# Softmax reciprocals on VectorE, memory sums moved up, and the output projection by column halves, in a decoder layer on eight cores

### What is the reference?

```python
def reference(x, mem, rp_table, norm_mix, w_in, ...):
    h = rms_norm(x, norm_mix[l])
    proj = h @ w_in[l]                                   # x: (16, 2048, 1024), w_in: (1024, 3088)
    qa, ka, va, qg, kg, vg, glr, rg = jnp.split(proj, offsets, axis=-1)
    o_a = moba_attention(qa, ka, va, rp_table)           # 8 heads of 64, block-sparse, softmax
    log_a = jax.nn.log_sigmoid(glr @ w_gate_up[l] + b_gate[l]) / G_GATE_NORM
    o_g = gla_chunked(qg, kg, vg, log_a)                 # 4 heads, gated linear attention
    o_g = rms_norm(o_g, g_norm[l]).reshape(B, T, G_WIDTH) * jax.nn.silu(rg)
    x = x + jnp.concatenate([o_a, o_g], axis=-1) @ w_out[l]
    h = rms_norm(x, norm_xattn[l])
    m = rms_norm(mem, norm_mem[l])
    qx = (h @ w_xq[l]).reshape(B, T, X_HEADS, X_HEAD_DIM)
    kx, vx = jnp.split(m @ w_xkv[l], 2, axis=-1)         # 256 memory tokens, 4 heads of 256
    s = jnp.einsum('bthd,bmhd->bhtm', qx, kx) * (X_HEAD_DIM ** -0.5)
    p = jax.nn.softmax(s, axis=-1)
    x = x + jnp.einsum('bhtm,bmhd->bthd', p, vx).reshape(B, T, D_MODEL) @ w_xo[l]
    h = rms_norm(x, norm_mlp[l])
    x = x + jnp.square(jax.nn.relu(h @ w_up[l])) @ w_down[l]
    return rms_norm(x, norm_final)
```

### What was edited?

Both reciprocals of softmax sums, 64 of attention heads and 32 of memory heads, are made by one VectorE `reciprocal` in place of two ScalarE activations. The sums of the last memory head are put right behind those of the third, and the filler weight before the xo projection is regrouped. The output projection runs through all four tiles of its first column half, then through the second half, and its last two transposes move into the next projection (groups but the last). The stored bf16 copies of `w_in` and `w_out` are written at a later use, by one use and by two, so that these slabs are read as f32 that much longer. The load of the final gains is issued at another job.

```diff
-        at = row % 2 + (1 if name == "w_in" else 0)
+        at = row % 2 + (2 if name in ("w_in", "w_out") else 0)
         self.slabs.append((key, row if uses > at else -1, uses == at))
...
                 xs(h + 1)
-            else:
-                slot(2, 1)
-            P.add("xl", bank=P.pool(), frees=("xln.act",), h=h, **b)
-            slot(1, 1)
+            P.add("xl", bank=P.pool(), frees=("xr.dve",), h=h, **b)
+            slot(1 if h < 3 else 4, 1)
...
+    def op_columns(ws, ci):
+
+        b = dict(s=ci // NG, g=ci % NG)
+        for c in range(2):
+            for t in range(TT):
+                P.add("op", bank=P.pool(), frees=("op.dve",), w=ws[c], t=t, c=c, **b)
+                if c:
+                    if t >= 2:
+                        norm2(1, HC, t - 2)
+                    norm1("op", b["s"], b["g"], t)
...
-            for _ in residual("op", ws, ci, 1):
-                pass
-            waits = [3]
+            if i < ngrp:
+                op_columns(ws, ci)
+                waits = [None, 2, None, 3]
+            else:
+                for _ in residual("op", ws, ci, 1):
+                    pass
+                waits = [3]
...
-                        if j.t == 0 and j.c == 0:
+                        if j.n % 8 == 0:
...
-                elif j.kind == "ho":
-                    lo, oo = (64, 0) if j.h % 2 == 0 else (0, 64)
-                    e.wait_ge(S["pv.pe"], j.at)
-                    if j.n:
-                        e.wait_ge(S["ho.dve"], j.n)
-                    e.activation(rl[lo:lo + 64, :], bank[lo:lo + 64, :], AF.Ln).then_inc(S["hln.act"], 1)
-                    e.wait_ge(S["hln.act"], j.n + 1)
-                    e.activation(rl[oo:oo + 64, :], rl[lo:lo + 64, :], AF.Exp, scale=-1.0).then_inc(S["ho.act"], 1)
...
-                elif j.kind == "xl":
-                    e.wait_ge(S["xl.pe"], j.n + 1)
-                    if j.n:
-                        e.wait_ge(S["xp.dve"], 2 * j.n)
-                    e.activation(rlx[:, :], bank[:, :], AF.Ln).then_inc(S["xln.act"], 1)
-                    e.wait_ge(S["xln.act"], j.n + 1)
-                    e.activation(rlx[:, :], rlx[:, :], AF.Exp, scale=-1.0).then_inc(S["xl.act"], 1)
...
                 elif j.kind == "ho":
-                    oo = 0 if j.h % 2 == 0 else 64
-                    e.wait_ge(S["ho.act"], j.n + 1)
+                    lo, oo = (64, 0) if j.h % 2 == 0 else (0, 64)
+                    e.wait_ge(S["pv.pe"], j.at)
+                    if j.n:
+                        e.wait_ge(S["ho.dve"], j.n)
+                    e.reciprocal(rl[oo:oo + 64, :], bank[lo:lo + 64, :]).then_inc(S["hr.dve"], 1)
+                    e.wait_ge(S["hr.dve"], j.n + 1)
                     e.tensor_tensor(mixT[oo:oo + 64, j.h // 2, :], bank[oo:oo + 64, :], rl[oo:oo + 64, :],
                                     ALU.mult).then_inc(S["ho.dve"], 1)
...
                 elif j.kind == "xl":
-                    e.wait_ge(S["xl.act"], j.n + 1)
+                    e.wait_ge(S["xl.pe"], j.n + 1)
+                    if j.n:
+                        e.wait_ge(S["xp.dve"], 2 * j.n)
+                    e.reciprocal(rlx[:, :], bank[:, :]).then_inc(S["xr.dve"], 1)
+                    e.wait_ge(S["xr.dve"], j.n + 1)
                     for mt in range(2):
                         e.tensor_tensor(big[:, 2 * j.h + mt, :], PTx[:, (2 * j.n + mt) % 4, :], rlx[:, :],
                                         ALU.mult).then_inc(S["xp.dve"], 1)
...
-                elif j.kind == "rp" and j.n == 0:
-                    e.wait_ge(S["rp.pe"], 1)
+                elif j.kind == "lr" and j.n == 1:
+                    e.wait_ge(S["lr.pe"], 2)
                     e.dma_start(out=gfin[:], in_=gfin_d).then_inc(S["gfin"], 16)
```

More of the change, by code:

```diff
@@ L610, in build @@
                 "ssq.act lnv.act rstd.act qp.act kp.act vp.act gp.act vg.act lr.act ga.act sp.act rp.act mt.act "
-                "ex.act hln.act ho.act gb.act gk.act gd.act gln.act gr.act gs.act kx.act vx.act wk.act vw.act xs.act xln.act xl.act "
+                "ex.act gb.act gk.act gd.act gln.act gr.act gs.act kx.act vx.act wk.act vw.act xs.act "
                 "up.act fsq.act fln.act fr.act "
                 "const.dve t5c.dve start.dve xn.dve norm2.dve qp.dve kp.dve ks.dve gp.dve vg.dve gm.dve top.dve "
-                "gate.dve t5.dve ho.dve gq.dve gc.dve gr.dve gn.dve ge.dve gf.dve kx.dve vx.dve wk.dve vw.dve op.dve xp.dve xo.dve ones.dve up.dve "
+                "gate.dve t5.dve hr.dve ho.dve gq.dve gc.dve gr.dve gn.dve ge.dve gf.dve kx.dve vx.dve wk.dve vw.dve op.dve xr.dve xp.dve xo.dve ones.dve up.dve "
                 "dn.dve fin.dve "
```

### What did one profiled run look like?

How to read it: one execution, slowest core, us unless ns; L and a number is a source line. 1 busy time by engine, 2 the same in 40 slices (tenths; PEclk the granted TensorE clock), 3 DMA queues, 4 the chain that set the end, 5 groups by cost and what they waited for, 6 DMA issues and landing times.

```text
span 2230.6 us, 35995 instructions; the slowest of 8 cores (2214.4 to 2230.6 us)
## 1 busy us (share of the span) xinstructions
PE 2045.6 (92%) x10576; PEld 983.6 (44%) x10784; DVE 1112.1 (50%) x2103; ACT 1030.4 (46%) x2197; POOL 150.1 (7%) x247
## 2 busy tenths in 40 slices
PE   5877889989999999999899998999999999999898
PEld 2433344444444444444444444444454444444443
DVE  4465345553554635446366535556355544445434
ACT  3453254434555456554443444444555436554312
POOL 2000001000000000000000000000000000000000
PEclk9899999999999999999999999999999999999999
DMA  9879859998487632336234632336233352334343
GB/s 191 146 143 209 167 94 183 185 220 214 104 202 188 207 131 87 123 107 227 102 124 151 216 134 99 129 123 219 95 113 138 137 189 90 131 112 144 114 151 114
DMA packets 98243, 331.91 MB, mean 149 GB/s; under 512 B 7480, under 2 KB 57032, under 8 KB 70544
## 3 DMA queue, kind: packets, MB, share of 16 engines
q0 software_dynamic: 78544, 243.62, 42.8%
q1 hardware_dynamic: 19520, 85.98, 11.3%
HBM read 331.75 MB, written 50.33 MB: 171 GB/s over the span
## 4 chain that ended last, share of the span: by engine, by line
PE 73%; DMA 9%; DVE 6%; ACT 6%; issue 6%; ACTq 0%; SPq 0%; DVEq 0%; POOLq 0%
PE pbank L882 18%; PE pbank L874 17%; PE pbank L717 8%; PE pbank L755 4%; PE pbank L845 4%; PE pbank L853 4%; PE pbank L765 4%; PE pbank L866 4%; PE pbank L721 4%; DMA sb_wsl<-w_in 2%; DMA wcopy<-sb_VA 2%; PE pbank L711 2%; DMA sb_wsl<-w_up 1%; DVE sb_hAC L1081 1%; DMA sb_wsl<-w_out 1%
## 5 line engine op out<-in xcount | busy, mean ns | idle before, releaser
L953 ACT ACTIVATE sb_PT<-pbank 128x512 bf16<-128x512 f32 (+3 forms) x640 | 327.9, 534 | 418.1 <-DVE pbank L1135 337.0
L874 PE MATMUL pbank<-sb_hAC,sb_wsl 128*128 128x512 bf16 (+2 forms) x2077 | 447.7, 360 | 15.0 <-DVE sb_hAC L1081 6.6
L874 PEld LDWEIGHTS pbank<-sb_hAC,sb_wsl 128*128 128x128 bf16 x2112 | 196.7, 98 | 225.5 <-issue 22.9
L882 PE MATMUL pbank<-sb_wsl,sb_big 128*128 128x512 bf16 x1124 | 268.5, 381 | 11.3 <-DVE sb_big L1234 5.4
L1222 DVE SCALAR_TENSOR_TENSOR sb_x<-pbank,sb_stat,sb_x 128x512 f32<-128x512 f32 x256 | 191.2, 748 | 164.5 <-PE pbank L882 162.3
L1234 DVE TENSOR_TENSOR sb_big<-sb_rtmp 128x512 bf16<-128x512 bf16 x256 | 108.7, 425 | 302.6 <-ACT sb_rtmp L1026 302.2
L1026 ACT ACTIVATE sb_rtmp<-pbank 128x512 bf16<-128x512 f32 x256 | 152.1, 597 | 176.4 <-PE pbank L874 168.2
L755 PE MATMUL pbank<-sb_QTx,sb_KTx 73*128 73x512 bf16 (+3 forms) x640 | 224.4, 352 | 4.4 <-ACT sb_rlx L1019 1.5
L765 PE MATMUL pbank<-sb_PT,sb_VA 128*128 128x512 bf16 (+3 forms) x603 | 209.9, 350 | 10.8 <-ACT sb_PT L953 10.5
L882 PE MATMUL pbank<-sb_kmT,sb_big 128*128 128x512 bf16 x876 | 206.2, 380 | 1.2
L717 PE MATMUL pbank<-sb_hAC,sb_wsl 128*128 128x512 bf16 x781 | 183.4, 389 | 20.6 <-DMA sb_wsl<-w_in 17.5
(11 more groups left out here) (161 smaller groups left out, 2274.6 us busy)
## 6 DMA issues: line engine op xcount, KB each, us to landing
sb_wsl<-wcopy POOLq DMA_DIRECT2D x139, 1024.0 KB, 5.3
sb_kmT<-wcopy POOLq DMA_DIRECT2D x43, 1024.0 KB, 5.4
wcopy<-sb_wsl SPq DMA_DIRECT2D x18, 1024.0 KB, 8.0
out<-sb_x SPq DMA_DIRECT2D x32, 512.0 KB, 6.6
sb_x<-x SPq DMA_DIRECT2D x28, 512.0 KB, 9.1
sb_xt<-x SPq DMA_DIRECT2D x27, 512.0 KB, 6.0
sb_wsl<-w_in POOLq DMA_DIRECT2D x13, 1024.0 KB, 22.5
sb_wsl<-w_up POOLq DMA_DIRECT2D x12, 1024.0 KB, 16.3
```

Of the source, the lines that this page charges most:

```text
L874: i = e.matmul(bank[:, c0:c1], wk[:, k, cb * 128:(cb + 1) * 128], hAC[:, HC, k, c0:c1], start=k == 0, stop=k == 7)
L882: i = e.matmul(bank[:, :], big[:, k, tsl], wk[:, k, :], start=k == 0, stop=k == 7)
L953: e.activation(PT[:, j.n % 4, j.c:512], bank[:, j.c:512], AF.Exp).then_inc(S["ex.act"], 1)
```

### How long did it take before?

| | before |
|---|---|
| time, median of 3 runs | 2228.22 us (2227.87 to 2235.17) |
| profiled execution, its own time | 2232.19 us |
| its span, slowest core | 2230.6 us |
| spans of the 8 cores | 2214.4 to 2230.6 us |
| PE busy | 2045.6 us (92%) |
| VectorE (DVE) busy | 1112.1 us (50%) |
| ScalarE (ACT) busy | 1030.4 us (46%) |
| granted TensorE clock, mean | 0.977 of full speed |

### What was expected?

The prediction took TensorE to bound the kernel; +20 us memory attention, +20 us attention heads, 12 us back from the output projection, 8 us from a quieter ScalarE and nil for later copies gave +20 us: 2248 us, range 2205 to 2290.

### Faster or slower?

Run time went up by 6.3%.

| | before | after |
|---|---|---|
| time, median | 2228.37 us | 2369.39 us (2368.62 to 2374.37) |
| ratio to before | | 1.0632, 95% interval 1.061 to 1.0654 |
| span of the profiled execution, slowest core | 2230.6 us | 2367.1 us |
| granted TensorE clock of that core | 0.977 | 0.959 |

The changed kernel is slower by 6.3%, 141 us, outside the range given.

What follows compares the result with a forecast made beforehand.

Steps and rivals of the forecast that it cites:

- That TensorE bounds the kernel and that its waits are what counts: TensorE, busy for 92% of the span: only its waits can be won, and new ones lose time one for one.
- The price of a reciprocal: On VectorE: assumed as four passes, 2.8 us each, 265 us in all for 96 reciprocals over 512 columns.
- The attention heads: Other VectorE work queues behind each of 64 reciprocals; mostly absorbed, 0.3 us on each, 20 us added.
- The memory chain: Memory attention, third head's sums to xo projection: 8.4 us of VectorE work, about half covered; 20 us added.
- The output projection by halves and a quieter ScalarE give 20 us back: Less wait for the second w_out slab and some norm latency, 12 us together; a quieter ScalarE gives 8 us back.
- the later copies: Stored weight copies written later: more f32 reads but fewer early stores, put at nil.
- The rival of the prediction: Reciprocal costs one pass, 0.69 us: shorter chain, nothing queues, about 2211 us; chance of faster by over 0.5%: 0.39.

### Why was the prediction wrong?

The main cause: each of 96 VectorE reciprocals holds that engine's in-order queue for 3.355 us, and TensorE's stream depends on that queue every few microseconds by way of other work. With all reciprocals put back on ScalarE the kernel took 1.0056 times the time before, against 1.0632 for the change: 5.8 of the 6.3 points. With everything left in place and each reciprocal replaced by a 0.69 us copy (the division left out) it took 0.9861: it is the length of the instruction.

- That TensorE bounds the kernel and that its waits are what counts: right. Of the 133 us between the spans of the changed kernel and of the same with ScalarE's reciprocals, 100 us are TensorE idle, and 33 us are its matmuls taking longer at a lower granted clock (0.959 against 0.978). The clock was not in the sum at all.
- The price of a reciprocal, assumed as four passes, 2.8 us: it measured 3.355 us, 4.9 passes of 0.69 us, so the estimate was 17% short. This matters little: with 3.355 us the same sum gives about 2256 us. The Trainium skill, page "VectorE: DVE Perf Modes", section "First, the fixed hardware budget", names a repeat count of 8. Read as eight passes that is an estimate of 5.5 us, by which the sum gives about 2287 us. The measurement decides: 3.355 us, short of eight passes.
- The attention heads, put at 0.3 us each because three scores ahead and six banks would absorb most of a held queue: this is the step that failed most. Putting just these 64 back on ScalarE brought 3.2 points, 70 us, 1.1 us each. Adding 64 divisions that nobody reads to the kernel before cost 7.5%, 167 us, 2.6 us of each 3.34 us. Nothing waits for the result of these, so their loss is blocking, not a longer chain; in the change itself TensorE's one wait for a normalised attention head grew only from 2.7 to 6.3 us. The lookahead didn't absorb it. The queues are chained, VectorE to ScalarE to VectorE to TensorE, as one stretch of the changed kernel's timeline shows (start, duration, engine, line, idle before and releaser; VectorE, then ScalarE, then TensorE):

```profile
1238.57 3.35 DVE L1140 RECIPROCAL sb_rl<-pbank 64x512 f32<-64x512 f32 x1
1242.02 0.69 DVE L1142 TENSOR_TENSOR sb_mixT<-pbank,sb_rl 64x512 bf16<-64x512 f32 x1
1242.75 0.76 DVE L1240 TENSOR_TENSOR sb_big<-sb_rtmp 128x512 bf16<-128x512 bf16 x2
1243.54 0.43 DVE L1133 TENSOR_TENSOR pbank<-pbank,sb_t5b 128x256 f32<-128x256 f32 x1
1245.26 0.43 DVE L1240 TENSOR_TENSOR sb_big<-sb_rtmp 128x512 bf16<-128x512 bf16 x1 [1.28 <-ACT sb_rtmp L1024]
```

```profile
1244.07 0.60 ACT L966 ACTIVATE sb_PT<-pbank 128x512 bf16<-128x512 f32 x1 [4.05 <-DVE pbank L1133]
1244.56 0.59 ACT L1024 ACTIVATE sb_rtmp<-pbank 128x512 bf16<-128x512 f32 x1
```

```profile
1241.21 1.24 PE L895 MATMUL pbank<-sb_wsl,sb_big 128*128 128x512 bf16 x5
1243.32 0.71 PE L895 MATMUL pbank<-sb_wsl,sb_big 128*128 128x512 bf16 x2 [0.87 <-DVE sb_big L1240]
1245.83 0.38 PE L895 MATMUL pbank<-sb_wsl,sb_big 128*128 128x512 bf16 x1 [1.80 <-DVE sb_big L1240]
```

  The relative-bias addition (L1133) stands behind the reciprocal. ScalarE waits 4.05 us for it, with the MLP's relu (L1024) in its queue behind the exponential, though that relu's operand is there. The last square comes 1.28 us after VectorE is free again, and the down projection waits 0.87 and 1.80 us.
- The memory chain, at +20 us: right in kind, under-sized. These 32 reciprocals cost 2.4 points, 53 us, and the memory stages grew from 213.0 to 288.5 us over eight groups. The forecast counted only the wait of the xo projection. The trace shows the bank of the sums held for the whole division, and the next group's scores, which need a bank, waiting in front of everything else on TensorE: 29.4 us in 11 waits. The xo projection (15.2 us in 3 waits) and the memory scores (4.1 us in 4) wait for that bank too, since no job on TensorE waits for this reciprocal but to reuse its bank: 48.7 us in all, where the bank of the sums was waited for 1.5 us before. Copying the sums out first, to free the bank, wasn't tried. ScalarE's pair had freed that bank after its first pass of 0.60 us. In the last group, with no scores threaded in, the stage grew by 0.7 us only (20.0 to 20.7 us).
- "The output projection by halves and a quieter ScalarE give 20 us back", with the later copies at nothing: not seen. With the reciprocals on ScalarE the rest of the change measured 1.0056, 12 us slower. In the trace of that run the 7.9 us wait for the second `w_out` slab in the first group is gone, but 2.9 + 5.1 us in the second group and 3.1 us in the third have come (2.1 + 9.0 and 3.1 us in the change), where 0.6 us was waited before. There `w_out` is now still read as f32: seven such loads in place of three. So the waits for `w_out` rose from 8.5 to 11.2 us (14.1 us in the change), and the later copies weren't nothing. The waits for all weights together fell even so, from 34.5 to 23.6 us (24.6 us in the change), mostly those for `w_in` slabs (20.6 us before, 8.9 us in the change). In the memory stage that run took 231.1 us against 213.0 us before, and gave back 15.7 us at the xo projection, so the earlier sums and more filler moved time rather than saved it. Which part makes the 12 us wasn't tried and stays open.
- Together: the heads came out 50 us above their term, the memory heads 33 us, and the rest of the change 32 us. That is 115 of the 121 us by which the forecast was short; the other 6 us are within the intervals of the runs.
- The rival of the prediction, a reciprocal of one pass and 2211 us: its mechanism was right, and even under-sized. With the reciprocal as a one-pass copy the kernel took 0.9861 of the time before. Only its condition, 0.69 us, is not what the hardware does.

### What carries over to other kernels?

Before a step is moved to an engine "with room" (50% busy here), look at how long one of its instructions holds that engine's queue, and how often, not at the busy share. In this kernel, whose TensorE stream is fed through in-order VectorE and ScalarE queues, each microsecond for which VectorE's queue was held longer cost 0.6 to 0.85 us of the whole. The attention heads cost 70 us for 109 us net (215 us of division in place of 105 us of wait in the kernel with these back on ScalarE). The memory heads cost 53 us for 63 us net (107 + 22 us of division and wait in place of 66 us of wait, likewise). With idle divisions it was 167 us for 214 us and 81 us for 107 us, and the division's length alone cost 172 us for 256 us. By this account an idle wait at the front of a queue blocks as much as work does, so what a change costs is the new holding time less the old wait; the runs fit that, but none takes such a wait away by itself. On this chip a VectorE reciprocal of 512 f32 columns took 3.36 us against 1.2 us for ScalarE's ln and exp. And a PSUM bank that a long instruction reads is a bank held: 48.7 us of TensorE's waits here.

### What did the runs show of the hardware?

- The reciprocal took the same time on 64 as on 128 partitions: 3.355 us for 64x512 and 3.354 us for 128x512, from PSUM; 3.338 us and 3.346 us from SBUF. That is 6.5 ns for each of 512 columns; no run has another number of columns.
- TensorE's waits can cost twice, by the idle time and by the clock after it. In the third group's memory stage it stood 4.01 us behind a memory reciprocal, and when it resumed, matmuls of 512 columns started 0.43 us apart, where they had started 0.22 us apart before it. The granted clock of the 9 us from there is 0.50, the 1.2 GHz level. The timeline of TensorE, and the table of stretches (length, busy of PE, PEld, DVE, ACT, POOL, granted clock, DMA share, GB/s):

```profile
877.77 0.58 PE L768 MATMUL pbank<-sb_QTx,sb_KTx 73*128 73x512 bf16 x1 [4.01 <-DVE sb_rlx L1232]
878.15 0.63 PE L778 MATMUL pbank<-sb_PT,sb_VA 128*128 128x512 bf16 x1
878.58 0.63 PE L768 MATMUL pbank<-sb_QTx,sb_KTx 73*128 73x512 bf16 x1
...
882.63 0.59 PE L768 MATMUL pbank<-sb_QTx,sb_KTx 73*128 73x512 bf16 x1 [2.14 <-DVE sb_rlx L1232]
886.00 0.58 PE L778 MATMUL pbank<-sb_PT,sb_VA 128*128 128x512 bf16 x1 [2.79 <-ACT sb_PT L966]
```

```profile
842.00:864.00 22.00, 19.12 (x88) 8.30 (x86) 8.98 (x15) 11.43 (x24) 1.06 (x2) 0.92 0.31 110
864.00:878.00 14.00, 8.62 (x48) 4.35 (x48) 13.53 (x11) 6.51 (x14) 0.53 (x1) 0.94 0.22 75
878.00:887.00 9.00, 4.07 (x10) 1.14 (x9) 6.26 (x6) 2.34 (x7) 0.00 (x0) 0.50 0.00 0
```

  From 864 to 878 us VectorE is busy for 13.53 of 14 us, and TensorE for 8.62 us: for that stretch VectorE is the engine that bounds the kernel, in a program in which it is busy for 61% overall.
